# Layer 0 of a two-layer encoder rebuilt: split products in its projection, convolution taps laid under the projection, heads in pairs on TensorE, and weights loaded a stage ahead

## What was changed

In the projection, x and the weights are split into high and low parts as in `project_out`, every product becomes three in f32r, x is stationary for all of them, and glu is turned by TensorE. Weight pieces are loaded one by one into a region where `cat` will lie. Keys are kept once. From tile 4 on VectorE computes taps there: all of the first group's and the first 14 of the second group's first half.

In the window stage a unit is one tile with two heads of each key head. Scores use 64 rows for each head, p times v writes 64 partitions for each key head with v stationary, ScalarE scales the exponentials by the reciprocal before they are turned and copies all 1536 turned columns in one instruction, and the result needs no turning. VectorE does the remaining taps, GpSimd none. `convolve` is given a share of them to reach. The output weights of layer 0 are loaded at the end of this stage; three of the eight pieces of layer 1 are loaded during axial attention, the others without waiting for a buffer. The rows of the head order follow (`out_weight_rows`).

```diff
+def tap(nc, conv, glu, taps, conv_b, ct, at, part):
+
+    order = tap_order()
+    step, one = order[at] - TAPS // 2, slice(ct, ct + 1)
+    lo, hi = tap_reach(part, step)
+    weight = taps[:, one, order[at]:order[at] + 1]
+    if at == 0:
+        return nc.vector.tensor_scalar(conv[:, one, lo:hi], glu[:, one, lo:hi], weight, conv_b[:, one], ALU.mult, ALU.add)
+    return nc.vector.scalar_tensor_tensor(conv[:, one, lo:hi], glu[:, one, lo + step:hi + step], weight, conv[:, one, lo:hi], ALU.mult, ALU.add)
...
+PROMPT_PART = (0, SEQ[0])
+FIRST_PART = (SEQ[0], SEQ[0] + HALF - 16)
+SECOND_PART = (SEQ[0] + HALF - 16, TOK)
+SECOND_SPLIT = ((SEQ[0] + HALF - 16, SEQ[0] + HALF + 248), (SEQ[0] + HALF + 248, TOK))
+SOON_TAPS = 14
...
+        wh, wl = c.sb("w_high", [P, KD, AB_IN], F32R), c.sb("w_low", [P, KD, AB_IN], F32R)
...
+                for k in range(KD):
+                    if k < 6:
+
+                        sp.wait_ge(qkv_low, min(KD, ((k + 1) * UG - 1) // CHUNK + 1))
+                    else:
+                        sp.wait_ge(ug_low, k - 5)
+                    sp.dma_start(raw_ug[:, k % 6, :], win[:, k, ug_cols]).then_inc(ug_in[k], 16)
...
-                    for base, cols in ((0, WIN_Q), (WIN_Q, 2 * WIN_KVD)):
-                        for k in range(KD):
-                            last = nc.tensor.matmul(qkv_ps[:, base:base + cols], xT[:, u, k * P:(k + 1) * P],
-                                                    w[:, k, 2 * CONV + base:2 * CONV + base + cols],
-                                                    start=(k == 0), stop=(k == KD - 1))
...
+                def product(t, out, at, parts, arrived):
+                    for k in range(KD):
+                        if t == 0:
+                            pe.wait_ge(arrived, k + 1)
+                        cols = slice(k * P, (k + 1) * P)
+                        for n, (one, other) in enumerate(((xh, wh), (xh, wl), (xl, wh))):
+                            for lo, hi in parts:
+                                last = nc.tensor.matmul(out[:, lo:hi], one[:, t % 2, cols], other[:, k, at + lo:at + hi],
+                                                        start=(k == 0 and n == 0), stop=(k == KD - 1 and n == 2))
+                    return last
...
+                    product(t, qkv_ps, UG, ((0, WIN_Q),), qkv_low)
+                    if t:
+                        pe.wait_ge(k_ready, t)
+                    product(t, qkv_ps, UG, ((WIN_Q, CHUNK),), qkv_low).then_inc(qkv_done, 1)
+                    if t + 1 < TILES:
+                        turn_x(t + 1)
+                    if t:
+                        turn_glu(t - 1)
+                    product(t, ug_ps, 0, ((0, CONV), (CONV, UG)), ug_low).then_inc(ug_done, 1)
+                    pe.wait_ge(rotated, t + 1)
...
+                for t in range(TILES):
+                    rotate(t)
+                    if t + 1 < TILES:
+                        low_x(t + 1)
+                    if t == 0:
+                        for k in range(2, KD):
+                            low_ug(k)
+                    if t > GROUP_TILES[0]:
+                        convolve(STEP_TAPS // 2, GROUP_TILES[0] if done[0] + STEP_TAPS // 2 <= len(prompt) else 2 * GROUP_TILES[0])
+                    v.wait_ge(sig_ready, t + 1)
+                    nc.vector.tensor_tensor(sig[:], ug_ps[:, 0:CONV], sig[:], ALU.mult).then_inc(gl_ready, 1)
+                    if t >= GROUP_TILES[0]:
+                        convolve(STEP_TAPS // 2, GROUP_TILES[0] if done[0] + STEP_TAPS // 2 <= len(prompt) else 2 * GROUP_TILES[0])
...
-                            pool.tensor_tensor(conv[:, i:i + 1, lo:hi], conv[:, i:i + 1, lo:hi],
-                                               product[:, at % RING:at % RING + 1, lo + step:hi + step], ALU.add).then_inc(summed, 1)
...
+                for k in range(KD):
+                    for side, rows in enumerate(out_weight_rows(m, 0, k)):
+                        sp.dma_start(early[k][DH * side:DH * (side + 1)], rows.rearrange("p (j n) -> p j n", j=2)).then_inc(weights_in, 16)
+                sp.wait_ge(weights_in, 32 * KD)
...
-                            last = nc.tensor.matmul(s_ps[:, h * HALF:h * HALF + NK], q[:, u % TURN, (head // 2) * P:(head // 2 + 1) * P],
-                                                    keys[:, place[kv, head % 2], bass.ds((i * TURN + u) * P, NK)], start=True, stop=True)
+                    for j in range(2):
+                        for kv in range(WIN_KV):
+                            rows, h = slice(DH * kv, DH * (kv + 1)), 2 * kv + j
+                            last = nc.tensor.matmul(s_ps[:, h * HALF:h * HALF + NK], q[rows, t % RING, (2 * part + j) * P:(2 * part + j + 1) * P],
+                                                    keys[rows, t * P:t * P + NK], start=True, stop=True)
+                    last.then_inc(scores, 1)
...
-                                last = nc.tensor.matmul(o_ps[:, head * DH:(head + 1) * DH], pT[:, b, (h * 3 + k) * P:(h * 3 + k + 1) * P],
-                                                        values[:, bass.ds(i * TURN + u + k, 1), kv * DH:(kv + 1) * DH],
-                                                        start=(k == 0), stop=(k == 2))
+                    for k in range(3):
+                        for kv in range(WIN_KV):
+                            last = nc.tensor.matmul(o_ps[DH * kv:DH * (kv + 1), part * 2 * P:(part + 1) * 2 * P], values[:, t + k, kv * DH:(kv + 1) * DH],
+                                                    pT[:, n % 2, (k * G + 2 * kv) * P:(k * G + 2 * kv + 2) * P], start=(k == 0), stop=(k == 2))
+                    last.then_inc(o_done, 1)
...
-                        nc.vector.tensor_copy(pT[:, b, CUT:G * NK], t_ps[:, CUT:G * NK]).then_inc(pT_dve, 1)
...
+                for n in range(UNITS):
+                    if n + 1 < UNITS:
+                        soft(n + 1)
+                    convolve(0.02 + 0.98 * (n + NEAR) / UNITS)
+                    if n + 1 < UNITS:
+                        invert(n + 1)
+                    convolve(0.02 + 0.98 * (n + FAR) / UNITS)
...
-                                nc.scalar.activation(product[:, at % RING:at % RING + 1, :], glu[:, one, 0:CUT_TOKENS + MID], ACT.Copy,
-                                                     scale=weight).then_inc(scaled, 1)
...
+                def norm(n):
+                    b = n % 2
+                    act.wait_ge(inverse, n + 1)
+                    for h in range(G):
+                        last = nc.scalar.activation(sm[:, b, h, :], sm[:, b, h, :], ACT.Copy, scale=mx[:, b, 6, h:h + 1])
+                    last.then_inc(normed, 1)
...
+                    nc.scalar.activation(pT[:, n % 2, :], t_ps[:], ACT.Copy).then_inc(pT_act, 1)
...
+                for n in range(UNITS):
+                    copy(n)
+                    if n + 1 < UNITS:
+                        exps(n + 1)
+                        norm(n + 1)
...
-                for k in range(KD):
-                    if k >= 2:
-                        sp.wait_ge(w_low, k - 1)
-                    for side in range(2):
+                for k in range(EARLY, KD):
+                    for side, rows in enumerate(out_weight_rows(m, layer, k)):
+                        sp.dma_start(raw_weight(k)[DH * side:DH * (side + 1), :], rows).then_inc(w_in[k], 16)
+                load(Tile(0, 0))
+                sp.dma_start(ident[:], m["ident"]).then_inc(tables_in, 16)
+                sp.dma_start(gain[:], row_broadcast(m["ln1_g"][layer])).then_inc(tables_in, 16)
+                sp.dma_start(shift[:], row_broadcast(m["ln1_b"][layer])).then_inc(tables_in, 16)
+                sp.dma_start(wr[:], m["moe_router"][layer].rearrange("(k p) n -> p k n", p=P)).then_inc(tables_in, 16)
+                load(Tile(0, 1))
...
+                sp.wait_ge(scores, number(GROUP_TILES[0], 0, 2 * SET))
+                for k in range(len(early)):
+                    for side, rows in enumerate(out_weight_rows(m, 1, k)):
+                        sp.dma_start(early[k][DH * side:DH * (side + 1)], rows.rearrange("p (j n) -> p j n", j=2)).then_inc(weights_in, 16)
...
+            early = [early_weight(under_keys, k) for k in range(3)]```

Of the many rows of the order three places matter. TensorE, window stage, before: one unit with the turning of a finished tile. (s_ps are scores, t_ps turned probabilities, o_ps the result.)

```order
L432 MATMUL s_ps<-keys,q 128x384
L432 ISA
L432 MATMUL s_ps<-keys,q 128x384 x3
L460 REGISTER_ALU
L464 MATMUL t_ps<-ident,o 128x128 x4
L445 MATMUL t_ps<-ident,sm 128x128 x12
L447 REGISTER_ALU
```

More of the change, by code:

```diff
@@ L199, in _ @@
+                win = m["ab_w_in"][0].rearrange("(k p) n -> p k n", p=P)
                 sp.dma_start(ident[:], m["ident"]).then_inc(ident_in, 16)
[L200 to L211, removed]
+                load(0)
@@ new lines, in convolve @@
+                def convolve(count, ready):
+                    v.wait_ge(glu_ready, ready)
```

(35 more changed lines are left out.)

613 lines of the change are left out of this document (284 added, 329 removed).

## What the kernel has to compute

```python
h = x @ w_in                                   # 1024 -> 512 u, 512 gate, 512 q, 128 k, 128 v
conv_out = silu(layer_norm(depthwise_conv(u * sigmoid(gate), w, width=31) + b))
q, k = rope(q), rope(k)                        # 8 query heads of 64, 2 key heads
s = q @ k.T * 64 ** -0.5                       # keys within 128 tokens of the query
p = exp(s - m) / (sum(exp(s - m)) + exp(sink - m))
attn_out = p @ v
mix = concat([conv_out, attn_out]) @ w_out
```

## The kernel as it stood

| | us |
|---|---|
| median of 3 executions | 4053.07 (4053.01 to 4056.72) |
| profiled execution | 4054.61, its span 4052.8 |
| PE, DVE, ACT, POOL busy | 3559.1, 2558.3, 2051.5, 589.4 |
| layer 0: projection, window and taps, norm, output projection start at | 0, 331, 682.4, 724.1 |
| experts 0 from about | 930 |
| layer 1: projection, attention, output projection start at | 1940, 2277, 2806.1 |

### Its profile

How to read it: one execution, slowest core, us unless ns; L and a number is a source line. 1 busy time by engine, 2 the same in 40 slices (tenths; PEclk the granted TensorE clock), 3 DMA queues, 4 the chain that set the end, 5 groups by cost and what they waited for, 6 DMA issues and landing times. The chain is left out here.

```text
span 4052.8 us, 55505 instructions
## 1 busy us (share of the span) xinstructions
PE 3559.1 (88%) x19780; PEld 2878.7 (71%) x19780; DVE 2558.3 (63%) x3835; ACT 2051.5 (51%) x2785; POOL 589.4 (15%) x540
## 2 busy tenths in 40 slices
PE   8997676693999999998799689997976999999993
PEld 7885554483999999997355345554856999999993
DVE  1115997456676667665465568885556766676665
ACT  1113554322666666664133578885223666666664
POOL 0003775001011111110011000000001111111102
PEclk9998777795999999999899899998988999999997
DMA  2100000324778778774321100002245777787774
GB/s 108 32 24 30 14 18 1 115 111 149 258 238 253 240 247 256 241 250 120 149 83 68 58 26 26 21 21 63 104 151 179 249 248 247 239 257 247 248 234 153
DMA packets 359325, 585.25 MB, mean 144 GB/s; under 512 B 17216, under 2 KB 283456, under 8 KB 357696
## 3 DMA queue, kind: packets, MB, share of 16 engines
q1 hardware_dynamic: 332800, 486.52, 35.9%
q0 software_dynamic: 14336, 50.34, 5.6%
q10 hardware_dynamic: 12096, 47.19, 2.9%
HBM read 505.36 MB, written 78.64 MB: 144 GB/s over the span
## 5 line engine op out<-in xcount | busy, mean ns | idle before, releaser
L1083 PE MATMUL h_ps<-xT,high 128*128 128x384 f32 x3584 | 1066.2, 360 | 2.8 <-DVE xT L1205 2.8
L1201 DVE TENSOR_TENSOR low<-raw,high 128x2048 fp32r<-128x2048 f32 x384 | 877.1, 2285 | 147.9 <-ACT high L1145 147.9
L1084 PE MATMUL h_ps<-xT,low 128*128 128x192 f32 x3584 | 905.4, 253 | 0.0
L1145 ACT ACTIVATE high<-raw 128x2048 fp32r<-128x2048 f32 x384 | 732.8, 1909 | 282.9 <-PE yp_ps L1116 176.1
L1084 PEld LDWEIGHTS h_ps<-xT,low 128*128 128x128 f32 x3584 | 684.7, 191 | 1.3
L1083 PEld LDWEIGHTS h_ps<-xT,high 128*128 128x128 f32 x3584 | 675.7, 189 | 4.9 <-issue 3.4
L1272 DVE TENSOR_TENSOR gate_up<-h_ps,cross 128x384 f32<-128x384 f32 x256 | 142.9, 558 | 309.1 <-ACT cross L1164 307.8
L407 POOL TENSOR_TENSOR conv<-conv,product 128x497 f32<-128x497 f32 (+14 forms) x240 | 243.5, 1050 | 437.7 <-ACT product L575 437.7
L1008 POOL TENSOR_TENSOR still<-still 128x1 f32<-128x1 f32 x96 | 25.8, 269 | 1659.9 <-DVE work L1289 1298.6
L1164 ACT ACTIVATE cross<-h_ps 128x384 f32<-128x384 f32 x256 | 125.4, 490 | 279.0 <-PE h_ps L1087 278.8
L1408 PE MATMUL qkv_ps<-w_in,xT 128*128 128x512 f32 x576 | 254.7, 598 | 9.5 <-ACT xT L1428 6.9
(11 more groups left out here) (220 smaller groups left out, 6419.1 us busy)
## 6 DMA issues: line engine op xcount, KB each, us to landing
raw<-moe_w_gate SPq DMA_DIRECT2D x128, 1024.0 KB, 5.8
raw<-moe_w_up SPq DMA_DIRECT2D x128, 1024.0 KB, 8.2
raw<-moe_w_down SPq DMA_DIRECT2D x128, 1024.0 KB, 8.6
rows_x<-x ACTq DMA_DIRECT2D x36, 512.0 KB, 2.6
x<-x SPq DMA_DIRECT2D x24, 512.0 KB, 3.5
rows_acc<-ax ACTq DMA_DIRECT2D x24, 512.0 KB, 2.9
r<-rows_acc SPq DMA_DIRECT2D x24, 512.0 KB, 7.6
rows_qT_parts<-qT ACTq DMA_DIRECT2D x12, 1024.0 KB, 3.9
```

The source lines that it names most:

```text
L1083: nc.tensor.matmul(ps, wh[:, n, k, :], xT[:, u, k, :, :].rearrange("p s n -> p (s n)"), start=(k == 0), stop=False)
L1084: nc.tensor.matmul(ps[:, 0:SLOTS], wl[:, n, k, :], xT[:, u, k, 0, :], start=False, stop=False)
L1145: nc.scalar.activation(split_view(high, at), piece_view(at), ACT.Copy).then_inc(high_ready, 1)
L1201: nc.vector.tensor_tensor(split_view(low, at), piece_view(at), split_view(high, at).bitcast(F32), ALU.subtract).then_inc(low_ready, 1)
```

## Forecast, written ahead of the run

TensorE was taken to bound the projection, VectorE the window stage, and weight arrival the output projections' starts. Gains 56 + 116 + 24 + 22 = 218; 4054.6 - 218 - 1.5 = 3835, stated as 3836 us, range 3808 to 3888.

## Timing with the edit

New time over old: 0.9431, so faster.

The changed kernel takes 3823.18 us (median of 4, 3820.97 to 3826.09) against 4053.53 (median of 4, 4053.01 to 4056.72): a ratio of 0.9431, 95% interval 0.9414 to 0.9447. The forecast was 3836, range 3808 to 3888. The profiled span fell from 4052.8 to 3820.3 us.

What follows compares the result with a forecast made beforehand.

Steps and rivals of the forecast that it cites:

- all four parts: Gains forecast: projection 56 us, window stage 116, output projection of layer 0 24, of layer 1 22.
- 1: Window stage: TensorE becomes the bound, scores not overlapping, clock low, 11.1 us a unit; +46 us, 3882; chance 0.17.
- 2: Projection and window stage: taps stay at 848 ns although GpSimd is gone; +38 and +50 us, 3924; chance 0.04.
- 4: Output projections: starts don't gain, TensorE waits for subtractions or loads queue; half of 46 us lost, 3859; chance 0.07.
- 5: Whole kernel slower than before, by the window unit on TensorE growing from 9.1 to 18.6 us; chance 0.01.
- The tile of 21.3: Projection: a steady tile's split products and transposes on TensorE take 21.3 us instead of 26.1, with taps hidden under it.
- 23 x 9.1: Window stage: 23 units at 9.1 us each, 209 us of the stage's forecast 235.
- the sum of the chain: Window stage: ScalarE's normalise, turn, copy, exponentials, reciprocal wait and hand-overs; 8.4 us a unit at high clock, 9.7 at low.
- at the present mean clock, 0.76, half of each: Window stage: units split evenly between 8.4 us at the high clock and 9.7 at the low, giving 9.1.
- Rival 6: Window stage chain at high clock with short hand-overs, unit 8.5 us; projection's tile 0 early at 29; 3819; chance 0.1.
- if the two heads on separate row halves do not overlap: Window stage: without overlap a unit's scores take 2.84 us on TensorE at the high clock; with it 1.4.
- Rival 3: Window stage: TensorE's three mode changes a unit cost time; +12 us (3848) at 0.5 us each, +25 (3861) at 1; chance 0.08.

Runs made afterwards that it cites:

- experiment 4: The changed kernel with 130 dependent GpSimd additions of 128x500 f32, on buffers nobody reads, added to the window stage: 3925.1 us.
- experiment 2: Two edits of the changed kernel: 240 of the window stage's 248 taps left out, 3824.1 us; or the four normalising copies left out, 3812.2 us.

## Looking back

### Why the prediction was right

The mechanisms of all four parts held, and rivals fell: 1 by the doubled scores (+1.3), 2 by taps of 0.66 us under the projection and by experiment 4, 4 by both starts, 5 by the result. The total missed by 13 us. Two sizes of opposite sign, 12.4 us more gain than forecast in the window stage and 4.4 less in the projection, make 8 of them, and most of the rest comes from stages that I had put at 0. That the projection's error took a third off the window stage's was luck.

**Projection**, forecast -56, measured -51.6. The tile of 21.3 came out at 21.46: 512 columns at 0.233 and 256 at 0.117, where I took 0.228 and 0.114, against transposes of x at 0.11 for my 0.127. The uncovered taps took 7.8 instead of 7.4. A tap is 0.66 us (twelve in 7.99), not 0.62: unrolled code saved nothing that shows, and the cover was wide enough. Tile 0 ended at 34.6 instead of 32.2:

```profile
13.34 0.63 PE L299 MATMUL qkv_ps<-w_high,x_high 128*128 128x512 f32 x1
13.77 0.63 PE L299 MATMUL qkv_ps<-w_low,x_high 128*128 128x512 f32 x1
...
15.48 0.39 PE L299 MATMUL qkv_ps<-w_high,x_high 128*128 128x512 f32 x1
15.71 0.40 PE L299 MATMUL qkv_ps<-w_low,x_high 128*128 128x512 f32 x1
...
21.90 0.71 PE L299 MATMUL ug_ps<-w_high,x_high 128*128 128x512 f32 x2
...
25.66 0.72 PE L299 MATMUL ug_ps<-w_high,x_high 128*128 128x512 f32 x2 [0.72 <-DVE w_low L391]
```

TensorE's first products came 0.43 us apart instead of 0.23, although the profile gives the granted clock as 1.00 there, and q, k and v were done at 21.1 instead of 19.5. Then its own 48 products for u and gate filled the time from 21.9 to 34.3, with one wait of 0.72 us. The forecast had it finish 1.3 us behind VectorE's last piece, which came at 31.3 for 30; it had priced only VectorE and ScalarE in that stretch.

**Window stage**, forecast -116, measured -128.4: "23 x 9.1" was too much, by 23 x 0.47 = 11 us. The unit above, with its turn at the high clock, lasts 341.15 - 333.02 = 8.13 us, and one with its turn at the low clock

```profile
298.48 1.45 ACT L616 ACTIVATE pT<-t_ps 128x1536 f32<-128x1536 f32 x1 [2.91 <-PE t_ps L513]
...
305.04 2.82 PE L513 MATMUL t_ps<-ident,sm 128*128 128x128 f32 x12 [3.73 <-ACT sm L609]
307.89 1.45 ACT L616 ACTIVATE pT<-t_ps 128x1536 f32<-128x1536 f32 x1 [2.91 <-PE t_ps L513]
```

9.41, where the forecast had 8.4 and 9.7. So two steps were off. The larger one is the sum of the chain, 0.28 us too much at either clock: the copy overlaps with the first exponential by 0.1, and the hand-overs need less than the 0.25 allowed. The smaller one is "at the present mean clock, 0.76, half of each": 8.63 lies 0.39 of the way from 8.13 to 9.41, with a mean granted clock of 0.86, which gives 0.14. Rival 6 came near with its unit of 8.5, but not as it argued: the chain did not stay at the high clock. Outside the units, the stage reaches its first turn after 16.2 us (forecast 19) and needs 8.4 for the last unit (forecast 7). That ScalarE leads and VectorE stands just below is shown by experiment 2. The premise on scores ("if the two heads on separate row halves do not overlap", 2.84) was wrong: they take 1.6 us also without an overlap. It had no effect, because scores are covered up to twice their length.

**Rival 3**, the cost of mode changes, is hardly seen. In the trace of scores head by head TensorE starts the turn at 332.03, p times v at 333.49 and scores at 334.93. The twelve transposes last 1.53 us and a single one 0.27, so they come 1.26 / 11 = 0.115 apart, and p times v starts 1.46 after them instead of 12 x 0.115 = 1.38: 0.1 us for the change. For the next one the same sum, with 1.51 and 0.38, leaves 0.2. So a change costs 0.2 us at most, by this estimate. The Trainium skill, "TensorEngine Tiling (Array Packing)", Key Properties, names a drain at such a change; these rows bound it.

**Channel norm**, forecast 0, measured -2.3: same instructions, but TensorE came into it at a higher clock (0.86 against 0.79 over the stage), a side effect that I had not counted. (The experts and layer 1's attention were put at 0 too and gave 4.8, unexplained in part.) **Output projections**, forecast -24 and -22, measured -24.2 and -21.0: 19.6 and 24.6 us until the first tile, where 20 and 22 to 24 stood.

### What to carry to other kernels

Before counting gains, write each stage as a chain that goes round the engines and price each link at either clock; here one engine had 197 of 222 us busy, and taking two thirds of that away changed nothing. Give a nearly empty engine its work under a stage that another bounds. To move its tail into a wait of the next stage was not shown to gain (3820.9 against 3822.9). An idle GpSimd wasn't a free helper here: what it read and added beside a VectorE with two SBUF operands was paid for there.

### What was unexpected of the hardware

- A 64-row f32 matmul of 384 columns took 1.57 us for four, against 2.84 for four of 128 rows, in whichever order the row halves were issued, and two of them in one row half kept the same pace. Whether the 64-column outputs of p times v gain in the same way wasn't tried.
- 130 additions of 1.4 us (mean) on GpSimd cost VectorE 303 - 197 = 106 us, 0.8 us each, so that additions worth 179 us of an idle engine cost the kernel 102.
- With longer units the granted clock was lower: 0.74 instead of 0.86 with all taps in the window stage, where TensorE idled 149 us before its turns instead of 81, and these took 425 ns an instruction instead of 331.
